# The residual addition moved from GpSimd to VectorE ahead of the older tile's routing, in a fused mixing, routing and MoE kernel

**Profiler page.** The page is one execution under the profiler, slowest core; times in us unless marked ns, Lnnn a source line. Parts: engine busy times, 40 slices in busy tenths (PEclk is TensorE's granted clock), DMA queues, the critical chain, the costliest instruction groups (busy, mean ns, idle before and its releaser), DMA issues.

```text
span 1445.5 us, 25999 instructions
## 1 busy us (share of the span) xinstructions
PE 1323.6 (92%) x5756; PEld 910.8 (63%) x5757; DVE 897.0 (62%) x1401; ACT 741.2 (51%) x1063; POOL 530.3 (37%) x359
## 2 busy tenths in 40 slices
PE   7999997899998999999899999998999999999950
PEld 2457654545455777677676667776777777777730
DVE  3566666916887646667566675576666456676616
ACT  4200006725335446666566665676666456676623
POOL 1100000013666422445445454544445454455430
PEclk9999999999999999999999999999999999999975
DMA  9944404042221636999999999999999888899966
GB/s 342 303 157 160 154 8 121 1 161 88 88 81 45 233 116 231 331 294 326 325 293 321 308 323 307 310 295 312 302 327 313 228 219 262 277 322 315 296 160 220
DMA packets 121321, 335.17 MB, mean 232 GB/s; under 512 B 26289, under 2 KB 28437, under 8 KB 121028
## 3 DMA queue, kind: packets, MB, share of 16 engines
q1 hardware_dynamic: 82344, 279.40, 54.1%
q0 software_dynamic: 38656, 55.16, 17.5%
q10 hardware_dynamic: 284, 0.16, 0.1%
HBM read 306.64 MB, written 62.32 MB: 255 GB/s over the span
## 4 chain that ended last, share of the span: by engine, by line
PE 46%; DMA 27%; DVE 11%; SPq 6%; issue 4%; ACT 3%; POOL 1%; DVEq 1%; ACTq 0%; POOLq 0%
DMA raw<-in_w_up_dram 23%; PE ps L1732 8%; PE ps L1733 8%; PE ps L1734 8%; PE ps L1591 5%; PE ps L1832 5%; DMA arena<-in_w_ada_dram 3%; SPq L596 3%; PE ps L1685 3%; PE ps L1812 3%; DVE arena L1208 1%; SPq L664 1%; SPq L558 1%; PE ps L1596 1%; PE ps L1566 1%
## 5 line engine op out<-in xcount | busy, mean ns | idle before, releaser
L798 POOL DMA_INDIRECT y_acc<-arena,idxs x166 | 318.3, 1918 | 357.7 <-DMA y_acc<-arena,idxs 210.8
L498 DVE TENSOR_TENSOR lo_ring<-raw,hi_gate_up (+1 forms) x128 | 287.6, 2289 | 152.7 <-ACT hi_gate_up L1001 152.7
L1001 ACT ACTIVATE hi_gate_up<-raw (+1 forms) x128 | 238.1, 1909 | 109.0 <-SPq L678 80.8
L1732 PE MATMUL ps<-hi_gate_up,xTh 128*128 x664 | 266.2, 401 | 7.9 <-DVE xTl L1432 5.1
L1734 PE MATMUL ps<-hi_gate_up,xTl 128*128 x664 | 259.2, 390 | 0.0
L1733 PE MATMUL ps<-lo_ring,xTh 128*128 x664 | 259.0, 390 | 0.0
L1832 PE MATMUL ps<-raw,aT 128*128 x332 | 159.0, 602 | 10.0 <-ACT aTh L1061 9.8
L1732 PEld LDWEIGHTS ps<-hi_gate_up,xTh 128*128 128x128 f32 x664 | 124.8, 188 | 37.5 <-issue 14.1
L1734 PEld LDWEIGHTS ps<-hi_gate_up,xTl 128*128 128x128 f32 x664 | 124.6, 188 | 25.0
L1733 PEld LDWEIGHTS ps<-lo_ring,xTh 128*128 128x128 f32 x664 | 124.8, 188 | 24.3
L1591 PE MATMUL ps<-arena 128*128 128x384 f32 (+1 forms) x432 | 134.2, 472 | 1.1 <-DVE arena L1172 1.1
(11 more groups left out here) (254 smaller groups left out, 1924.5 us busy)
## 6 DMA issues: line engine op xcount, KB each, us to landing
raw<-in_w_gate_dram SPq DMA_DIRECT2D x128, 512.0 KB, 5.8
raw<-in_w_up_dram SPq DMA_DIRECT2D x128, 512.0 KB, 8.6
raw<-in_w_down_dram SPq DMA_DIRECT2D x64, 1024.0 KB, 11.7
arena<-in_w_ada_dram SPq DMA_DIRECT2D x32, 512.0 KB, 6.8
arena<-in_x_prompt_dram SPq DMA_DIRECT2D x16, 512.0 KB, 7.2
arena<-in_w_ada_dram SPq DMA_DIRECT2D x3, 2048.0 KB, 16.7
x_rows<-arena SPq DMA_DIRECT2D x8, 512.0 KB, 2.9
h_rows<-arena SPq DMA_DIRECT2D x8, 512.0 KB, 2.6
```

Of the source, the lines that this page charges most:

```text
L498: return eng.tensor_tensor(lo_of(e, m), raw_of(e, m), hi_of(e, m).bitcast(F32), ALU.subtract)
L798: pool.indirect_dma_start(out=y_acc[h], out_offset=bass.IndirectOffsetOnAxis(ap=idxs[b][:, 0:1], axis=0), in_=yw[b][:, HALF[h]], in_offset ...
L1001: act.activation(hi_of(e, m), raw_of(e, m), ACT.Copy).then_inc(round_gu, 1)
L1732: pe.matmul(out, at_h[:, k, :], w_h, start=first, stop=False)
```

**Starting point.**

| what | value |
|---|---|
| median of 3 runs | 1448.12 us (1446.77 to 1448.97) |
| profiled execution, span | 1445.5 us |
| PE, DVE, ACT, POOL busy | 92%, 62%, 51%, 37% of the span |
| 312 to 460 us, the tiles | PE 139.68, DVE 109.18, ACT 59.94, POOL 77.35 us of 148 |
| 460 to 545 us, the shared expert | PE 79.56, DVE 45.38, ACT 40.61, POOL 32.78 us of 85 |
| one half of the product of a tile, L1685 x16 | 7.0 to 7.1 us; 8.81 us in the one that began at 386.08 us, after the 1.95 us wait of L1716 |
| residual addition, POOL L768 | begins at 364.43, 383.48, 402.45, 419.01 and 435.58 us for tiles 3 to 7, about 2.35 us each |
| DVE L1269 to L1297, one `route_a` | 407.97 to 417.05 us; in it L1273 took 2.29 us beside POOL's L776 (2.39 us), and 0.18 us at 472.54 us, with no POOL work beside it |

**Reference program.**

```python
# x: 1024 prompt rows and 64 sample rows, D_MODEL 1024; 64 experts, top 6 of 4 of 8 groups
mix = jnp.concatenate([pool, attn], axis=-1) @ w_out
x = x + gt_m * rmsnorm(mix, norm_gains[1])                       # residual addition
h = (rmsnorm(x, norm_gains[2]) * (1 + sc_f) + sh_f)              # scale, then shift
ffn = routed_moe(h, w_router, router_bias, w_gate, w_up, w_down) + swiglu(h, ws_gate, ws_up, ws_down)
x = x + gt_f * rmsnorm(ffn, norm_gains[3])
```

**Modification.** The addition of the residual goes from POOL to DVE, right behind the first norm's scaling. `route_a(t-2)` goes from the head of a tile's DVE work to behind the second norm's scaling. `route_b` and `rank` are done a tile later inside the loop, so `rank(NT-4)` and `route_b(NT-4)` follow the loop. The column permutation goes from POOL's shift into DVE's second scaling and into the rows prepared for it; POOL's shift is on plain rows. On ACT the first root comes before the copy of the transposed rows, and the rounding of the shared weights comes last.

```diff
 # POOL, for t in range(NT)
-                if t >= LAG:
-                    pool.wait_ge(slots_s, t - LAG + 1)
-                    scatter_slots(t - LAG, 0, TOPK // 2)
-                pool.wait_ge(x_in[t], 32)
-                pool.wait_ge(res_s, t + 1)
-                pool.tensor_tensor(xf(t)[r, :], xf(t)[r, :], tmpf[r, :], ALU.add).then_inc(x1_s, 1)
-                if t >= LAG:
-                    scatter_slots(t - LAG, TOPK // 2, TOPK)
                 pool.wait_ge(h2a_s, t + 1)
...
-                pool.tensor_tensor(h2p[t % 2][r, :].rearrange("p (k q) -> p q k", k=KD),
-                                   junkf[r, :].rearrange("p (q k) -> p q k", k=KD),
-                                   rowsb[r, 2, c, :].rearrange("p (q k) -> p q k", k=KD), ALU.add).then_inc(h2_s, 1)
+                pool.tensor_tensor(h2p[t % 2][r, :], junkf[r, :], rowsb[r, 2, c, :], ALU.add).then_inc(h2_s, 1)
+                if t >= LAG:
+                    pool.wait_ge(slots_s, t - LAG + 1)
+                    scatter_slots(t - LAG, 0, TOPK)
 # ACT, for t in range(NT)
+                act.wait_ge(msm_s, t + 1)
+                act.activation(r1[r, t:t + 1], ss1[r, t:t + 1], ACT.Sqrt).then_inc(sqm_s, 1)
                 if t >= 1:
                     h2t_copy(t - 1)
-                if 1 <= t < 4:
-                    act.wait_ge(wsh_s, 48)
-                    act.activation(sh_hi(t - 1), sh_raw(t - 1), ACT.Copy).then_inc(wsh_hi, 1)
-                act.wait_ge(msm_s, t + 1)
-                act.activation(r1[r, t:t + 1], ss1[r, t:t + 1], ACT.Sqrt).then_inc(sqm_s, 1)
...
+                if 1 <= t < 4:
+                    act.wait_ge(wsh_s, 48)
+                    act.activation(sh_hi(t - 1), sh_raw(t - 1), ACT.Copy).then_inc(wsh_hi, 1)
 # DVE, for t in range(NT); the rows for the shift and the second scaling are now written permuted
-                if t >= 2:
-                    route_a(t - 2)
                 if t == NT - 1:
                     sh_x(0)
                 dve.wait_ge(ssm_s, t + 1)
...
+                dve.wait_ge(res_s, t + 1)
+                dve.wait_ge(x_in[t], 32)
+                dve.tensor_tensor(xf(t)[r, :], xf(t)[r, :], tmpf[r, :], ALU.add).then_inc(x1_s, 1)
                 if t == NT - 1:
                     sh_x(1)
-                if t >= 3:
-                    route_b(t - 3)
+                if t >= 4:
+                    route_b(t - 4)
                 if t == NT - 1:
                     sh_acts(0)
...
-                dve.scalar_tensor_tensor(junkf[r, :], xf(t)[r, :], r2[r, t:t + 1], rowsb[r, 1, c, :],
+                dve.scalar_tensor_tensor(junkf[r, :].rearrange("p (k q) -> p k q", k=KD),
+                                         xf(t)[r, :].rearrange("p (q k) -> p k q", k=KD), r2[r, t:t + 1],
+                                         rowsb[r, 1, c, :].rearrange("p (k q) -> p k q", k=KD),
                                          ALU.mult, ALU.mult).then_inc(h2a_s, 1)
+                if t >= 2:
+                    route_a(t - 2)
 # DVE, behind the loop
+            route_b(NT - 4)
             sh_act_rest(0)
             route_b(NT - 3)
 # PE, between the halves of tile t
-                    if t >= 3:
-                        rank(t - 3)
+                    if t >= 4:
+                        rank(t - 4)
 # PE, behind the loop
+            rank(NT - 4)
             pe.wait_ge(wsh_lo, 3)
             pe.wait_ge(res_s, NT - 1)
             sh_in(0)
             logits(NT - 2)
             rank(NT - 3)      # waits for maskb_s >= NT - 2 (route_a) and slots_s >= NT - 3 (route_b)
             pe.wait_ge(res_s, NT)
             for t in range(1, NT):
                 sh_t(t - 1)
                 sh_in(t)
```

More of the change, by code:

```diff
@@ L1213, in _ @@
                 for c in range(2):
-                    row = rowsb[:, kind, c, :]
-                    link(dve.tensor_tensor(row, pair(6 if c == 0 else 4), brow, ALU.add))
+                    row, sums_c = rowsb[:, kind, c, :], pair(6 if c == 0 else 4)
+                    by_k = row.rearrange("p (k q) -> p q k", k=KD)
                     if kind == 1:
-                        dve.scalar_tensor_tensor(row, row, 1.0, grow, ALU.add, ALU.mult).then_inc(row_s, 1)
-                    elif gain_row is not None:
+                        link(dve.tensor_tensor(acc[c], sums_c, brow, ALU.add))
+                        dve.scalar_tensor_tensor(by_k, acc[c].rearrange("p (q k) -> p q k", k=KD), 1.0,
+                                                 grow.rearrange("p (q k) -> p q k", k=KD), ALU.add, ALU.mult).then_inc(row_s, 1)
+                    elif kind == 2:
+                        dve.tensor_tensor(by_k, sums_c.rearrange("p (q k) -> p q k", k=KD),
+                                          brow.rearrange("p (q k) -> p q k", k=KD), ALU.add).then_inc(row_s, 1)
+                    else:
+                        link(dve.tensor_tensor(row, sums_c, brow, ALU.add))
                         dve.tensor_tensor(row, row, grow, ALU.mult).then_inc(row_s, 1)
-                    else:
-                        dve.sem_inc(row_s, 1)
             pooling()
```

**Estimate beforehand.** PE, nearly always busy in the tiles, was taken as the bound there; behind the loop, waits for DVE's late routing. A shift of 9.7 + 1.7 us, about 11 us, gave 1459 us (1453 to 1464, 8 times in 10).

**Outcome.** The edit cost 0.82% of the run time.

| | before | after |
|---|---|---|
| median | 1448.12 us (1438.72 to 1448.97, 5 runs) | 1457.49 us (1454.27 to 1461.01, 5 runs) |
| span of the profiled execution | 1445.5 us | 1457.0 us |

The ratio is 1.0082, 95% interval 1.0061 to 1.0103: the changed kernel is slower, by 9.4 us between the medians (some 12 us by the ratio), in the forecast range of 1453 to 1464 us and near its 1459 us.

What follows compares the result with a forecast made beforehand.

Steps and rivals of the forecast that it cites:

- The gain in the tiles: In the nine tiles, 3.4 us of slot waits, about 1.7 us of slower matmuls and 0.3 us more go: 5.4 us.
- The first shared product: Behind the loop, rank(NT-4) ahead of it waits for route_b(4); it starts near 447.6 instead of 451.46 us.
- The second wait: Behind the loop, rank(NT-3) waits for route_a(6) and route_b(5) until 470 to 471 us; PE idles some 13 us.
- The restart: After the idling of some 13 us behind the loop, PE pays about 1.7 us more on restarting.
- The end: The shared expert and the expert stage waiting for its last store move by 9.7 + 1.7 us, about 11 us.
- The strongest case for a faster kernel: Behind the loop the rank does not hold PE; only 3.9 us gained remain, 1444 us; faster by over 0.2%: 5%.

**Why the prediction was right.**

The main cause of the loss: behind the loop TensorE (PE) stands idle for the routing that VectorE (DVE) now does late. It waits 6.14 us before the first product of the shared expert and 13.46 us before the second, where it had waited 4.65 us before the first and not at all before the second. With the routing order alone put back, the rest of the change left as it is, the kernel took 1441.45 us instead of 1457.49 us, and was faster than the kernel before (ratio 0.9974, 0.9959 to 0.9989).

- The gain in the tiles. Forecast: PE's waits for slots and the slow product behind them go, and the last product ends near 440.4 us. It ended at 440.25 us, and in the tiles PE no longer waits for DVE. In three further traces with the same tiles the transposes behind it began 1.0 to 2.3 us later, so a hit within 0.2 us has luck in it. DVE took 15.3 us a tile in the later tiles (409.95 to 425.27 us) against PE's 16.5 us, less than the 16 to 17.5 us forecast. The addition alone is worth 7.6 and 10.1 us between medians in the order of the kernel before (4.8 and 5.0 us by the end of the shared expert in the traces), and 9.2 us in the new order.
- The first shared product. Forecast: it starts near 447.6 us, since the first rank behind the loop waits for scaling, addition, a subtraction and the slots. It started at 447.70 us.
- The second wait. Forecast: the next rank waits for `route_a(6)`, which starts only behind the last tile's second scaling; PE idles some 13 us, up to 470 or 471 us. It idled 13.46 us, up to 470.68 us. Errors nearly cancelled here: the last tile's scaling ended 13.3 us behind the start of the first product instead of 12.0 us (it read strided, 2.05 us instead of 1.28 us, and the product took 0.5 us more), while `route_a(6)` took 8.4 us instead of 9.1 us and `route_b` its lower bound of 1.3 us.
- The restart. Forecast: 1.7 us, and a shift of 11 us in all. The shift was 10.5 us at the first transposes of the shared expert and 12.8 us at the second, so the restart cost 2.3 us. It fell to 11.2 us at the fourth: there PE waits in both kernels for the experts that DVE picks, 2.16 us before and 2.24 us after, but the product behind that wait ran at a granted clock of 0.65 before (488.60 to 493.50 us) and 1.00 after (501.66 to 504.70 us). It was 13.2 us from the seventh on, behind a wait of 1.7 us for the table of slots. Neither was foreseen, and they nearly cancel.
- The end. Forecast: everything behind moves by the same 11 us. The shift was 13.2 us at the copy ahead of the shared expert's last store, 11.5 us between the profiled spans, 9.4 us between the medians (some 12 us by the ratio). The stretch behind that copy took 889 to 896 us in the profiled runs of ten kernels. The kernel with the addition alone on DVE, profiled twice, took 888.9 and 895.5 us there although its last copies began within 0.2 us of each other, so a spread of that size needs no edit; its cause stays open. With 13.2 us in the stage and 9.4 us at the end, the forecast of 1459 us came within 1.5 us partly by luck. The sign and the two waits were forecast rightly.
- The strongest case for a faster kernel was priced at 1444 us: a rank that does not hold PE behind the loop. It did hold PE. Moving both ranks on PE and the dependent work on DVE gave 1448.56 us, 8.9 us less than the change. The rest was not had by the order behind the loop: DVE still had one routing to do there, and PE waited 7.5 us for it.
- The permutation. The prediction gave the strided read no price. It took 2.07 us instead of 1.28 us per tile, with PE waiting for DVE in no tile, but on the path in the last one: without it the end of the shared expert came 2.4 us earlier, and the kernel took 1452.93 us, which is not clear of noise against 1457.49 us (ratios 1.0056, 1.0030 to 1.0082, and 1.0082, 1.0061 to 1.0103).

**What to carry to other kernels.**

A reordering that removes the waits of a steady loop has to be followed to the loop's end: work deferred by a tile comes due behind the loop, where the engine that hid it has nothing left to hide it with. Look there for in-order instructions (here two small rank groups) that stand ahead of long independent work, and for two engines waiting in turn. Split a change into its parts before keeping or dropping it: here the addition alone on VectorE gave 0.9967 (0.9945 to 0.9989) and again 0.9931 (0.9911 to 0.9951), and the order that came with it cost 16 us.

**What was unexpected of the hardware.**

A DVE scaling of 128x1024 f32 elements took 2.07 us when it read one input from SBUF with a step of eight elements, and 1.28 us with both in order. POOL's shift did the same permutation in what it wrote, and there it cost next to nothing: 2.39 us permuted, 2.34 us plain. The Trainium skill, page "SBUF — State Buffer", section "Door 1: The DMA port swizzle", says that SBUF accesses are at full speed while consecutive ones fall into the same 16-byte line, which four f32 elements fill, and pay a penalty at each new line. By that rule, DVE's read agrees, and POOL's write shows no such penalty.

The slow restart was the other. The product behind a wait of 13.46 us ran at a mean granted clock of 0.69, and with the second rank moved behind the second product, the product behind a wait of 7.95 us ran at 0.53. The length of the wait alone does not say what follows: behind a wait of 2.16 us a product ran at 0.65 in the kernel before, and behind one of 2.24 us, at the same place in the program, at 1.00 in the changed kernel.
